# A two-layer flow-step backbone: conditioning of the input projection in pairs, its first 512 columns multiplied between them, constant products in the closings

**Profile.** One profiled execution on the slowest core, in us unless ns is written; L12 is line 12 of the kernel. 1 busy time (PEld: TensorE's weight loads), 2 busy tenths in 40 slices (PEclk: granted clock), 3 DMA queues, 4 the chain that ended last, 5 costly groups with the idle time before them and its releaser, 6 DMA issues.

```text
span 3339.2 us, 48636 instructions
## 1 busy us (share of the span) xinstructions
PE 3174.2 (95%) x17323; PEld 2768.2 (83%) x17323; DVE 2181.4 (65%) x3132; ACT 1119.2 (34%) x1567; POOL 180.8 (5%) x211
## 2 busy tenths in 40 slices
PE   5899999989999999999997999989999999999999
PEld 2588756788998989989886996678899899898997
DVE  1347656488989889889896687657456463333335
ACT  2122323352333323323334333444233233332332
POOL 0002023000000000000000112300000000000000
PEclk8799999989999999999998999999999999999999
DMA  9865475256676667666762431125545444444442
GB/s 306 291 210 170 155 228 168 77 188 216 220 224 208 220 224 228 217 217 218 225 204 89 126 125 61 64 76 171 170 138 170 157 151 127 132 125 127 128 129 102
DMA packets 422060, 566.28 MB, mean 170 GB/s; under 512 B 17688, under 2 KB 280464, under 8 KB 421552
## 3 DMA queue, kind: packets, MB, share of 16 engines
q1 hardware_dynamic: 419648, 560.02, 52.3%
q0 software_dynamic: 1344, 4.33, 0.4%
q10 hardware_dynamic: 944, 0.32, 0.0%
HBM read 560.93 MB, written 3.67 MB: 169 GB/s over the span
## 4 chain that ended last, share of the span: by engine, by line
PE 83%; DVE 7%; DMA 3%; issue 3%; ACT 3%; SPq 1%; DVEq 0%; ACTq 0%
PE ps L1355 42%; PE ps L1363 34%; DMA ada_raw<-in_w_ada_dram 2%; PE ps L1441 2%; DVE ada_sums L1256 1%; DVE w_lo L816 1%; PE ps L1603 1%; DVE conv L1041 1%; DMA raw<-in_w_in_dram 1%; PE ps L1577 1%; PE ps L1591 1%; PE ps L1384 1%; ACT w_hi L544 1%; ACT facc L585 1%; PE ps L1564 1%
## 5 line engine op out<-in xcount | busy, mean ns | idle before, releaser
L816 DVE TENSOR_TENSOR w_lo<-raw,w_hi 128x1024 fp32r<-128x1024 f32 x672 | 826.1, 1233 | 793.5 <-ACT w_hi L544 774.8
L544 ACT ACTIVATE w_hi<-raw 128x1024 fp32r<-128x1024 f32 x672 | 710.9, 1059 | 1500.1 <-PE ps L1363 780.7
L1355 PE MATMUL ps<-h_hi,w_hi 128*128 128x384 f32 x2816 | 953.7, 339 | 10.6 <-DVE w_lo L816 10.6
L1355 PE MATMUL ps<-h_hi,w_lo 128*128 128x384 f32 x2816 | 945.5, 336 | 0.0
L1355 PE MATMUL ps<-h_lo,w_hi 128*128 128x384 f32 x2816 | 945.5, 336 | 0.0
L1363 PE MATMUL ps<-w_hi,hid_hi 128*128 128x512 f32 x1536 | 600.7, 391 | 2.6 <-DVE facc L1276 2.6
L1363 PE MATMUL ps<-w_lo,hid_hi 128*128 128x512 f32 x1536 | 598.1, 389 | 0.0
L1363 PE MATMUL ps<-w_hi,hid_lo 128*128 128x512 f32 x1536 | 598.1, 389 | 0.0
L1256 DVE SCALAR_TENSOR_TENSOR ada_sums<-ada_raw,cond,ada_sums 128x512 f32<-128x512 f32 x840 | 575.6, 747 | 0.0
L1355 PEld LDWEIGHTS ps<-h_hi,w_hi 128*128 128x128 f32 x2816 | 532.3, 189 | 27.1 <-issue 14.0
L1355 PEld LDWEIGHTS ps<-h_lo,w_hi 128*128 128x128 f32 x2816 | 532.4, 189 | 1.1
(11 more groups left out here) (184 smaller groups left out, 1902.1 us busy)
## 6 DMA issues: line engine op xcount, KB each, us to landing
raw<-in_w_mlp_dram SPq DMA_DIRECT2D x512, 512.0 KB, 3.8
ada_raw<-in_w_ada_dram SPq DMA_DIRECT2D x384, 512.0 KB, 4.7
raw<-in_w_in_dram SPq DMA_DIRECT2D x96, 512.0 KB, 4.7
raw<-in_w_out_dram SPq DMA_DIRECT2D x64, 512.0 KB, 3.7
out_dram<-x SPq DMA_DIRECT2D x6, 512.0 KB, 2.6
x<-in_x_sample_dram SPq DMA_DIRECT2D x1, 2048.0 KB, 9.9
pw_w<-in_w_conv_pw_dram POOLq DMA_DIRECT2D x2, 1024.0 KB, 6.8
x<-in_x_prompt_dram SPq DMA_DIRECT2D x1, 1024.0 KB, 4.9
```

The costliest lines, as they stand in the source:

```text
L544: nc.scalar.activation(w_hi[:, j % 4, :, :], raw[:, j % 4, :, :], ACT.Copy).then_inc(hi_ready, 1)
L816: nc.vector.tensor_tensor(w_lo[:, j % 4, :, :], raw[:, j % 4, :, :], w_hi[:, j % 4, :, :].bitcast(F32), ALU.subtract).then_inc(lo_ready, 1)
L1355: last = nc.tensor.matmul(ps[:, 2 * pair + t, 0:TOK], w[:, j % 4, k, P * t:P * t + P], v[:, kt + k, :], start=begin and k == 0 and i == 0, ...
```

**Timings so far.**

| | before |
|---|---|
| median of 3 runs | 3341.24 us (3338.23 to 3342.07) |
| the profiled execution's own time | 3340.98 us |
| its span | 3339.2 us |
| mean granted TensorE clock | 0.973 |
| TensorE busy | 3174.2 us, 95% |
| VectorE busy | 2181.4 us, 65% |
| ScalarE busy | 1119.2 us, 34% |
| read from HBM | 560.93 MB, 169 GB/s over the span |

**Computes.**

```python
mods = jnp.split(jax.nn.silu(cvec) @ lp['w_ada'] + lp['b_ada'], 6, axis=-1)
sh1, sc1, g1, sh2, sc2, g2 = [m[:, None, :] for m in mods]
h = rms_norm(x, lp['g_pre1']) * (1.0 + sc1) + sh1
z = h @ lp['w_in']                       # 2048 x 3072: q, k, v, pool, conv a, conv g
...
mix = jnp.concatenate([attn, pool, conv], axis=-1) @ lp['w_out']
x = x + g1 * rms_norm(mix, lp['g_post1'])
h = rms_norm(x, lp['g_pre2']) * (1.0 + sc2) + sh2
f = jnp.square(jax.nn.relu(h @ lp['w_mlp1'])) @ lp['w_mlp2']     # 2048 -> 8192 -> 2048
x = x + g2 * rms_norm(f, lp['g_post2'])
```

**Change tried.** In the first layer's start, conditioning blocks are taken in the order 0, 8, 1, 9, ..., so that a pair of blocks holds shift and scale of the same two tiles of `h`. They alternate between two PSUM banks. After each pair, its two tiles of `h` are formed, and the 512 KB of `w_in` with those 256 rows and the first 512 columns are loaded; the 24 matmuls of that unit are issued in four parts of six, between the matmuls of the pair two further on. The accumulation of four tiles by 384 tokens stays open over the eight units. Blocks 16 and 17 lie beside the second 512 columns, and the later blocks shift by two, so that 14 lie beside the attention. In `turn_x`, seven, five and one matmuls over constants are issued behind the three groups of transpositions; nothing reads their result.

```diff
-ADA_CU, ADA_QKV, ADA_MIX = 16, 20, 28
+ADA_CU, ADA_QKV, ADA_MIX = 16, 18, 26
+ADA_FIRST = (7, 6)
+X_BANKS = (4, 5)
+PAIRS = 8
...
 # sync engine
-            for j in range(4):
-                load_ada(0, 0, j, wait=False)
-            for j in range(4):
-                load_unit(j, 0, part(w_in, 0, 512 * j, CA0 * P), wait=False)
-            with sp.Fori(1, ADA_CU) as m:
-                for j in range(4):
-                    load_ada(0, m, j)
+            for i in range(PAIRS):
+                for h, m in enumerate((i, PAIRS + i)):
+                    for j in range(4):
+                        load_ada(0, m, j, wait=2 * i + h > 0, n=2 * i + h)
+                load_wide(i % 4, i // 4, w_in, 0, 2 * P * i, CA0 * P, wait=i >= 4)
...
 # scalar engine
-            for j in range(4):
-                w_high(j, 0)
...
+            for i in range(PAIRS):
+                if i >= 4:
+                    act.wait_ge(unit_used, i - 3)
+                w_high(i % 4, i // 4)
+                h_high(i)
...
 # vector engine
+            for i in range(PAIRS):
+                ada_copy(2 * i, ADA_FIRST[0])
+                ada_mods(0, i, 2 * i, ADA_FIRST[0])
+                if i:
+                    first_rows(i - 1)
+                ada_copy(2 * i + 1, ADA_FIRST[1])
+                ada_mods(0, PAIRS + i, 2 * i + 1, ADA_FIRST[1])
+            first_rows(PAIRS - 1)
...
 # tensor engine
+            def keep_warm(n, bank):
+
+                for i in range(n):
+                    nc.tensor.matmul(ps[:, bank, :], ident[:, :], cond[:, :, :].rearrange("p a b -> p (a b)"), start=True, stop=True)
+
             def turn_x(p, after=None):
...
+                    if t == 0:
+                        pe.wait_ge(mods_ready, (ADA_BLOCKS, ADA_BLOCKS + ADA_WIDE - 1, ADA_BLOCKS + ADA_WIDE)[p - 1])
+                        keep_warm(7, BANK_ADA)
+                    else:
+                        pe.wait_ge(f_added, 12 * p)
+                        keep_warm(5 if t == 1 else 1, BANK_ACC + 2)
...
+            def unit_rows(u, part):
+
+                if part == 0:
+                    pe.wait_ge(lo_ready, u + 1)
+                    pe.wait_ge(h_ready, u + 1)
+                for k, t in ((part // 2, 2 * (part % 2)), (part // 2, 2 * (part % 2) + 1)):
+                    for i, (w, v) in enumerate(((w_hi, h_hi), (w_hi, h_lo), (w_lo, h_hi))):
+                        last = nc.tensor.matmul(ps[:, t, 0:TOK], wide(w, u)[:, k, P * t:P * t + P], v[:, 2 * u + k, :],
+                                                start=u == 0 and k == 0 and i == 0, stop=u == PAIRS - 1 and k == 1 and i == 2)
+                if part == 3:
+                    last.then_inc(unit_used, 1)
+
+            for n in range(2 * PAIRS):
                 for j in range(4):
-                    ada_unit(m, j)
...
+                    ada_unit(n, j, ADA_FIRST[n % 2], n - 1)
+                    if j == 1 and n:
+                        ada_turn(n - 1, ADA_FIRST[(n - 1) % 2], n - 2)
+                    if n >= 4 and n % 2 == 0:
+                        unit_rows(n // 2 - 2, j)
+                if n == 0:
+                    turn_rows()
+                if n < 3:
+                    for g in range(4 * n, 4 * n + 4):
+                        turn_first_x(g)
+            ada_turn(2 * PAIRS - 1, ADA_FIRST[1], 2 * PAIRS - 2)
+            for u in range(PAIRS - 2, PAIRS):
+                for part in range(4):
+                    unit_rows(u, part)
...
-                    two_blocks(0, 0, ADA_CU, lambda j: pe.wait_ge(h_ready, 2 * j + 2))
-                    two_blocks(2, 2, ADA_CU + 2)
+                    two_blocks(2, 2, ADA_CU)
```

More of the change, by code:

```diff
@@ L330, in load_unit, with load_wide, load_ada @@
                 sp.dma_start(raw[:, j % 4, :, :], src).then_inc(raw_landed[j % 4], 16)
-            def load_wide(j, q, w, layer, row, col):
-                sp.wait_ge(lo_ready, 4 * q + j - 3)
+            def load_wide(j, q, w, layer, row, col, wait=True):
+                if wait:
+                    sp.wait_ge(lo_ready, 4 * q + j - 3)
                 src = w[layer, bass.ds(row, 2 * P), bass.ds(col, NC)].rearrange("(k p) n -> p k n", p=P)
                 sp.dma_start(wide(raw, j), src).then_inc(raw_landed[j % 4], 16)
-            def load_ada(layer, m, j, wait=True):
-                n = layer * ADA_BLOCKS + m
+            def load_ada(layer, m, j, wait=True, n=None):
+                n = m if n is None else n
                 if wait:
@@ L377, in _ @@
                 if first:
-                    for j in range(4):
[L379 to L383, removed]
+                    load_blocks(0, w_in, 2, CA0 * P + 2 * UC, (0, ADA_CU))
                 else:
@@ L413, in _ @@
                         load_pair(i + 1, 0, 2, i * 4 + (ADA_MIX + 2))
-                    with sp.Fori(0, 4) as i:
+                    load_pair(0, 1, 0, ADA_MIX + 12)
+                    for j in range(2, 4):
+                        load_out(0, 1, j)
+                    with sp.Fori(0, 3) as i:
                         for j in range(4):
-                            load_out(i, 1, j)
+                            load_out(i + 1, 1, j)
                 else:
@@ L561, in two_out, with h_high @@
                 return {3: lambda: copy_out(0, tile), 7: lambda: copy_out(1, tile + 2)}
[L563 to L566, removed]
+            def h_high(i):
+                act.wait_ge(full_ready, i + 1)
+                nc.scalar.activation(h_hi[:, 2 * i:2 * i + 2, :], full[:, 2 * i:2 * i + 2, :], ACT.Copy).then_inc(h_hi_ready, 1)
             def square_f(r, n, t):
@@ L665, in _ @@
                 nc.scalar.activation(full[:, 4 * j:4 * j + 4, P * b:P * b + P],
-                                     ps[:, 2 + g % 2, :].rearrange("p (t n) -> p t n", n=P), ACT.Copy).then_inc(x_copied, 1)
-            h_high()
-            for layer in range(DEPTH):
-                with act.Fori(0, 2) as i:
-                    eight_units(quad(layer, Q_IN) + i * 2, two_out(i * 4 + CA0))
+                                     ps[:, X_BANKS[g % 2], :].rearrange("p (t n) -> p t n", n=P), ACT.Copy).then_inc(x_copied, 1)
+            for i in range(PAIRS):
[3 more added lines that the diff above has]
+                h_high(i)
+            for layer in range(DEPTH):
+                if layer == 0:
+                    for j in range(4):
+                        act.wait_ge(unit_used, 4 + j + 1)
+                        if j == 3:
+                            copy_out(0, CA0)
+                            copy_out(1, CA0 + 2)
+                        w_high(j, 2)
+                    eight_units(2, two_out(CA0 + 4))
+                else:
+                    with act.Fori(0, 2) as i:
+                        eight_units(quad(layer, Q_IN) + i * 2, two_out(i * 4 + CA0))
                 act.wait_ge(acc_free, blk(layer, 4))
@@ L817, in w_low, with ada_copy, ada_mods @@
                                         ALU.subtract).then_inc(lo_ready, 1)
-            def ada_copy(n):
+            def ada_copy(n, bank=BANK_ADA):
                 dve.wait_ge(ada_used, 4 * n + 4)
-                nc.vector.tensor_copy(ada_s[:, :], ps[:, BANK_ADA, 0:UC]).then_inc(ada_copied, 1)
-            def ada_mods(layer, m, n):
+                nc.vector.tensor_copy(ada_s[:, :], ps[:, bank, 0:UC]).then_inc(ada_copied, 1)
+            def ada_mods(layer, m, n, bank=BANK_ADA):
                 dve.wait_ge(ada_turned, n + 1)
                 nc.vector.tensor_tensor(mods[:, layer, bass.ds(m * 2, 2), :],
-                                        ps[:, BANK_ADA, MOD:MOD + 4].rearrange("p (t g) -> p t g", g=2),
+                                        ps[:, bank, MOD:MOD + 4].rearrange("p (t g) -> p t g", g=2),
                                         pb[:, layer, bass.ds(m * 2, 2)].unsqueeze(2).to_broadcast([P, 2, 2]),
@@ L988, in _, with first_rows @@
             chain.link(nc.vector.tensor_scalar(nsinks[:, :, :], sinks[:, :, :], -1.0, None, ALU.mult))
[L989 to L1001, removed]
+            def first_rows(i):
+                kts = slice(2 * i, 2 * i + 2)
+                if i == 0:
+                    dve.wait_ge(x_copied, 12)
+                dve.wait_ge(mods_ready, 2 * i + 2)
@@ L1002, in _ @@
                 chain.link(nc.vector.scalar_tensor_tensor(
-                    out=coef[:, 0, bass.ds(i * 2, 2), :], in0=mods[:, 0, bass.ds(i * 2 + SC1, 2), :], scalar=1.0,
-                    in1=pa[:, 0, bass.ds(i * 2 + G_PRE1, 2)].unsqueeze(2).to_broadcast([P, 2, 2]), op0=ALU.add, op1=ALU.mult))
-                for t in range(2):
+                    out=coef[:, 0, kts, :], in0=mods[:, 0, SC1 + 2 * i:SC1 + 2 * i + 2, :], scalar=1.0,
+                    in1=pa[:, 0, G_PRE1 + 2 * i:G_PRE1 + 2 * i + 2].unsqueeze(2).to_broadcast([P, 2, 2]), op0=ALU.add, op1=ALU.mult))
@@ L1006, in _ @@
+                for kt in (2 * i, 2 * i + 1):
                     for g, a, b in GROUPS:
```

(65 more changed lines are left out.)

**Forecast.** The prediction took the opening to be bound by the `ada_raw` transfers (DMA 0.97 busy, 314 GB/s). Saving 20 us there and 7 us in the closings summed to -27 us: 3314 us, between 3301 and 3328.

**Effect.** Change in run time: -0.46%.

The changed kernel takes 3325.19 us (median of 5 runs, 3321.16 to 3326.56) against 3339.48 us for the kernel before (5 runs beside it). The ratio is 0.9954, with a 95% interval from 0.9943 to 0.9966: 14.3 us or half a per cent faster. That is just over half of the 27 us that were forecast.

What follows compares the result with a forecast made beforehand.

Steps and rivals of the forecast that it cites:

- from the last slot to the second 512 columns, before: Opening of the kernel before: 2.7 us to the first product, then 41.5 us for the first 512 columns; 44.2 us.
- last slot later (more `w_in`, slower start): Opening: 6.7 us for 2.1 MB more of `w_in`, 3 us because weights no longer fill x's turning; 9.7 us.
- from the last slot to the second 512 columns, after: Opening's end: two units behind the last block, the last waiting for its VectorE chain; 10 to 13 us, 11.5 summed.
- two blocks moved into the attention: Attention: two conditioning blocks moved there from the opening cost 3 us.
- gain from the first closing on: Three closings: constant products give faster transpositions and about 2 us at the restart; 2 to 3 us each, 7 in all.
- The overlap and its direction: Opening: the first 512 columns are multiplied while TensorE waits for DMA; the stage saves 20 us.
- the ring of four transfers would not starve: Opening: six products take 1.1 us, less than the 1.7 us of a 512 KB transfer at 314 GB/s.
- Half speed: Opening and closings: low clock starves the ring 20 us or more, constants outlast gaps; near 3350 us; chance of slower 0.04.

**Why the prediction was right in direction and off in size.**

Some words first: a slot is one of the four buffers through which `w_ada` comes in transfers of 512 KB; a pair is two conditioning blocks, with eight such transfers and one of `w_in`; the tail is the time from the last slot of the opening to the first product of the second 512 columns. A kernel told here as a variant is the changed kernel with one thing altered; the kernel before took 3337.71 us beside the variants and 3339.48 us beside the changed kernel.

The main cause of the measured outcome is the opening. Its first 512 columns no longer follow the conditioning (44.5 us from the last slot to the second 512 columns before) but are for six units of eight multiplied while it is loaded, and the second 512 columns begin 15.8 us earlier, at 157.78 us instead of 173.54 us. With the closings' constants taken out, so that only the opening and the places of the later blocks are changed, the kernel takes 3326.05 us against 3337.71 us, 11.7 us less, where the whole change brought 14.3 us.

Term by term, as forecast and as measured:

| term | forecast, us | measured, us |
|---|---|---|
| from the last slot to the second 512 columns, before | 44.2 | 44.5 |
| last slot later (more `w_in`, slower start) | 9.7 | 13.5 |
| from the last slot to the second 512 columns, after | 11.5 | 15.2 |
| two blocks moved into the attention | 3 | 4.9 |
| gain from the second 512 columns to the attention | 0 | 3.1 |
| gain from the first closing on | 7 | 1.8 |
| whole gain: first row, less the next three, plus the two gains | 27 | 15.8 (spans), 14.3 (medians) |

The 3.1 us stand in no term of the forecast. Without them the changed kernel would have taken some 3328 us, the upper end of the forecast's range; that it lies well inside is in part luck.

- The overlap and its direction were right. TensorE's waits for DMA were room enough for the products.
- The step that failed in the opening was that the ring of four transfers would not starve, because six products take 1.1 us and a transfer 1.7 us. This step left out the slot's own conditioning, 0.57 us, and the clock: a slot and its products take 1.8 us at the full clock, and 3.2 us while TensorE is at half speed, as it is behind the longest wait of each pair. So transfers fell from 314 to 282 GB/s, and a pair took 17.1 us. With the same products issued in threes over both blocks of the pair, it took 15.0 us, the last slot came 11.4 us earlier (131.20 us instead of 142.60 us) and the kernel took 3310.46 us, 27.3 us less than the kernel before. The ring's loss in this form of the change is thus about as large as the whole gain that it kept.
- The last slot was forecast 9.7 us later: 6.7 us for 2.1 MB more of `w_in`, and 3 us for a slower start. In front of the last slot the changed kernel loads seven transfers of `w_in` and the kernel before four, so 1.6 MB more, 5.0 us at 314 GB/s. With the parts of three the last slot comes only 2.1 us later than before (131.20 us against 129.09 us), so there was no loss at the start, and the rest of the 13.5 us is the ring's.
- Half speed, which was only the forecast's way to a slower kernel, happens in part: the granted clock is 0.76 from 50 to 100 us. That way put a slot with its products at 2.2 + 0.6 us, the products at half speed and the slot at the full one; it took 2.2 + 1.0 us. With one constant product behind each slot of the blocks without products, and the parts of six as they were, the clock was 0.98, a pair took 15.4 us and the kernel 3318.45 us, 6.7 us less, though this filled TensorE with idle work. So most of the 2.1 us that a pair lost is the clock's. The page "TensorE: Matmul & The Clock Gate" of the Trainium skill, section "HAM oscillation — how this bites in real kernels", describes short compute between transfer waits that restarts at the lower clock in every tile. The traces agree: behind idle times of 2.5 to 3.4 us ahead of each pair's products, the first six take 2.22 us instead of 1.25 us.
- The tail was forecast at 10 to 13 us and took 15.2 us. Its last 48 products, at half speed at their start, took 11.01 us; with the parts of three they took 8.45 us and the tail 12.0 us.
- The two blocks in the attention were put at 3 us. The rows of the chain before have 2.5 us for a block (slots of 1.00, 0.57 and 0.57 us for four of them, turning 0.34 us), so 5 us for two, and 4.9 us is what the stretch lost. TensorE's conditioning in the attention after, by groups (busy, mean ns, idle before; a matmul has two records; before it was x332 and 27.0 us):

```profile
L1469 PE MATMUL ps<-ada_raw,cond 128*32 128x256 f32 x400 | 32.4, 396 | 3.4 <-DVE mods L835 3.4
```

- The closings were put at 7 us, from transpositions that take 1.91 us instead of 3.93 us. The seven constant products took 6.17 us, as estimated, and most transpositions did become faster (eight in 1.06 us), but not all: the last eight of the first and third closing took 1.94 us, and the middle group of the second 3.93 us. None of this counts, as the first closing's 28.9 us are a chain over ScalarE and VectorE, which the forecast did not follow: 28.87 us before, 28.87 us after, 28.85 us with the constants removed. The second and third last as long as before too, within 0.03 us. Only the products behind a closing gain, by 1.2 us behind the first and 0.5 us behind the third, and nothing behind the second, where the first product again took 0.69 us after an idle of 3.28 us.
- Between the second 512 columns and the attention the changed kernel gains 3.1 us more. TensorE's wait for VectorE before the sums of the convolution's norm, 2.0 us before, is gone from its trace. No run isolates this; it stays open.

**What to carry to other kernels.**

When work is put between the slots of a transfer ring, add the slot's own work to it, at the clock that the engine really has after a wait, and compare the sum with one transfer; then spread the work evenly over all slots. Here the same products in threes instead of sixes gave another 13 to 15 us, and the sixes with the clock held between them 5 to 7 us. Before an engine's gaps are filled to keep its clock, follow the chain of waits through them: if the engine is not in it, its faster work gains nothing.

**What the hardware showed that was not expected.**

- A lighter load made the ring slower than a heavier one. With 5 of 24 products kept in six units (one run), transfers ran at 289 GB/s with a clock of 0.57 between 50 and 120 us; with all products, in threes, at 319 GB/s and 0.90; the kernel before, with none, had 310 and 0.65.
- The clock fell while TensorE was busy and rose while it was idle. Behind the first closing the products came at 0.33 us until 676.65 us and at 0.51 us from 676.99 us on, with no idle between. And the constants had not kept the clock up to there: it was at half with the last transpositions and the last constant, and back at full in the gap behind them, in which TensorE did nothing. By stretches (busy us of PE, PEld, DVE, ACT, POOL; clock, DMA share, GB/s):

```profile
671.00:672.50 1.50, 1.50 (x7) 1.35 (x6) 1.50 (x3) 1.50 (x5) 0.00 (x0) 0.50 0.00 0
...
674.00:675.50 1.50, 0.00 (x0) 0.00 (x0) 1.50 (x2) 1.50 (x5) 0.00 (x0) 1.00 0.00 0
675.50:677.00 1.50, 1.33 (x8) 1.33 (x9) 1.50 (x6) 0.76 (x3) 0.00 (x0) 1.00 0.11 30
677.00:678.50 1.50, 1.50 (x6) 1.50 (x6) 1.50 (x2) 0.56 (x1) 0.00 (x0) 0.50 0.90 261
```

So the restart at full speed lasted little more than a microsecond, and was worth only 1.2 us.
